# Reading x once in a decoder layer: the modulated input turned by TensorE, and one-pass decay exponents

**Profile.** The page is one execution under the profiler, slowest core; times in us unless marked ns, Lnnn a source line. Parts: engine busy times, 40 slices in busy tenths (PEclk is TensorE's granted clock), DMA queues, the critical chain, the costliest instruction groups (busy, mean ns, idle before and its releaser), DMA issues.

```text
span 957.8 us, 10753 instructions; the slowest of 8 cores (956.6 to 958.1 us)
## 1 busy us (share of the span) xinstructions
PE 855.2 (89%) x3834; PEld 568.8 (59%) x3834; DVE 848.1 (89%) x1086; ACT 580.7 (61%) x828; POOL 11.3 (1%) x7
## 2 busy tenths in 40 slices
PE   3767778997998898979999799999997999999987
PEld 1545556784565477968875456555553555655553
DVE  7888898899799999988889889988889989888898
ACT  1311212644544554647677598887776878977874
POOL 0000000000000000000000000000004000000000
PEclk9998889887999999999998788998999889988889
DMA  8999999999999999999999999999999999999994
GB/s 277 339 339 335 337 339 340 341 340 331 344 341 336 311 340 333 332 346 338 329 339 344 342 332 344 339 340 337 344 344 332 340 339 346 347 341 344 334 332 144
DMA packets 47209, 317.88 MB, mean 332 GB/s; under 512 B 5331, under 2 KB 5653, under 8 KB 10672
## 3 DMA queue, kind: packets, MB, share of 16 engines
q1 hardware_dynamic: 45506, 311.32, 95.4%
q10 hardware_dynamic: 1651, 5.89, 2.0%
HBM read 316.40 MB, written 0.52 MB: 331 GB/s over the span
## 4 chain that ended last, share of the span: by engine, by line
DMA 37%; PE 34%; DVE 22%; ACT 4%; issue 3%; SPq 0%; ACTq 0%; DVEq 0%
PE ps L1173 33%; DMA ring<-w_stream 24%; DMA ring<-w_ada_t 10%; DVE wL L865 8%; DVE ring L873 7%; ACT wH L606 2%; DMA ring<-w_first 1%; DVE wLmore L865 1%; DVE zL L1052 1%; DMA vecs<-vec 1%; ACT u2f L810 1%; DVE wsum L1018 0%; DVE kA L971 0%; PE ps L1462 0%; DVE mk L1012 0%
## 5 line engine op out<-in xcount | busy, mean ns | idle before, releaser
L865 DVE TENSOR_TENSOR wL<-ring,wH 128x1024 fp32r<-128x1024 f32 (+1 forms) x230 | 269.0, 1211 | 52.9 <-ACT wH L606 52.0
L606 ACT ACTIVATE wH<-ring 128x1024 fp32r<-128x1024 f32 (+1 forms) x230 | 232.3, 1046 | 114.8 <-DMA ring<-w_stream 89.3
L873 DVE CUSTOM_DVE_ANT_0 ring<-ring,csil 128x2048 f32<-128x2048 f32 x96 | 218.1, 2286 | 10.4 <-DMA ring<-w_ada_t 10.2
L1173 PE MATMUL ps<-uH,wH 128*128 128x512 f32 x208 | 90.8, 436 | 45.1 <-DVE uL L920 26.3
L865 DVE TENSOR_TENSOR wLmore<-ring,wHmore 128x1024 fp32r<-128x1024 f32 x68 | 85.5, 1300 | 7.1 <-ACT wHmore L606 7.0
L1173 PE MATMUL ps<-uH,wL 128*128 128x512 f32 x208 | 89.3, 429 | 0.0
L1173 PE MATMUL ps<-uL,wH 128*128 128x512 f32 x208 | 89.2, 429 | 0.0
L606 ACT ACTIVATE wHmore<-ring 128x1024 fp32r<-128x1024 f32 x68 | 69.8, 1061 | 18.7 <-DMA ring<-w_stream 11.4
L865 DVE TENSOR_TENSOR wLmore<-more,wHmore 128x1024 fp32r<-128x1024 f32 x64 | 75.2, 1217 | 6.4 <-ACT wHmore L606 6.1
L1173 PE MATMUL ps<-wHmore,u2H 128*66 128x512 f32 x176 | 74.7, 424 | 6.6 <-DVE wLmore L865 6.6
L1173 PEld LDWEIGHTS ps<-uH,wH 128*128 128x128 f32 x208 | 42.5, 205 | 63.3 <-issue 31.0
(11 more groups left out here) (222 smaller groups left out, 1500.8 us busy)
## 6 DMA issues: line engine op xcount, KB each, us to landing
ring<-w_stream SPq DMA_DIRECT2D x137, 1024.0 KB, 14.7
ring<-w_ada_t SPq DMA_DIRECT2D x96, 1024.0 KB, 12.5
more<-w_stream SPq DMA_DIRECT2D x48, 1024.0 KB, 19.6
ring<-w_first SPq DMA_DIRECT2D x8, 912.0 KB, 12.9
xk<-x_t SPq DMA_DIRECT2D x16, 256.0 KB, 13.6
xn<-x_nat ACTq DMA_DIRECT2D x4, 1024.0 KB, 11.0
ring<-w_stream SPq DMA_DIRECT2D x8, 512.0 KB, 20.4
out<-outf SPq DMA_DIRECT2D x2, 256.0 KB, 2.0
```

Of the source, the lines that this page charges most:

```text
L606: A_(split_half(i)[0][:, 0:size], raw, ACT.Copy).then_inc(S["w_hi"], 1)
L865: V.tensor_tensor(lo[:, 0:size], raw, hi[:, 0:size].bitcast(F32), ALU.subtract)\
L873: V.tensor_tensor_reduce(out=slot[:], in0=slot[:], in1=csil[:], scale=1.0, scalar=0.0, op0=ALU.mult, op1=ALU.add, accum_out=mod[:, i:i + 1])\
L1173: return nc.tensor.matmul(out_, lhsT, rhs, start=first, stop=last, skip_group_check=True)
```

**Starting point.**

- time, median of 3: 963.83 us
- profiled execution's own time: 959.88 us
- span of its slowest core (core 4): 958.1 us
- TensorE busy: 845.8 us (88%)
- VectorE busy: 846.9 us (88%)
- ScalarE busy: 577.8 us (60%)
- bytes moved, mean rate: 317.88 MB, 332 GB/s
- chain that ended last: transfers 47%, VectorE 34%, TensorE 11%, ScalarE 4%, issue 4%
- mean granted TensorE clock, die 0 and die 1: 0.916 and 0.937

**Reference program.**

```python
u = x * (1.0 + sc1) + sh1                  # sc1, sh1 from silu(c) @ w_ada + b_ada
proj = u @ w_in                            # keys, queries, values of 4 GLA and 8 attention heads
log_a = jax.nn.log_sigmoid(gate_logits) / GLA_TAU
b = jnp.cumsum(log_a)                      # decay exponents of the GLA heads; scores use exp(b_t - b_s)
o_g = scores @ v_g                         # GLA heads, v_g = u @ w_vg
o_a = p @ v_a                              # attention heads, v_a = u @ w_va, p = softmax(q k + band)
x = layer_norm(ALPHA * x + (1.0 + g1) * y, ...)
```

**Modification.** The read of x as rows is gone. After the last key head TensorE turns the modulated input u, held in rounded halves uH and uL, block by block by a product with the identity ("turn"), and ScalarE copies it out of PSUM into `un` ("turn_e"). z is formed from `un`, so that the scale, the shift and the row sums of A go away. The residual's 66 rows of x are read late ("x_own"). The logarithmic decays `la` are split into rounded halves, and the exponents over the history are two one-pass products each instead of one f32 product. A copy and a masking move from VectorE to ScalarE, and the attention bias changes sign, so that a negation goes away.

```diff
@@ plan
+            if (j, part) == (AH - 1, 1):
+                base.extend(("turn", k) for k in range(4))
             fill()
     for part in range(8):                       # query group 0
-        if part == 4:
-            base.append(("x_nat", 0))
+        base.extend(("turn_e", k) for k in range(2 * part, 2 * part + 2))
+        if part >= 6:
+            base.append(("la_split", part - 6))
+        if part < 6:
+            base.extend(("turn", k) for k in range(2 * part + 4, 2 * part + 6))
         fill()
-        (1, 0): [("qevac", 0), ("expo", 0)], (1, 1): [("qT", 0), ("expe", 0)], (1, 2): [("qTe", 0), ("expo", 1)],
+        (1, 0): [("qevac", 0), ("expo", 0), ("la_split", 2)], (1, 1): [("qT", 0), ("expe", 0)],
+        (1, 2): [("qTe", 0), ("expo", 1), ("la_split", 3)],
-        (3, 0): [("qevac", 2), ("gmask", 3)], (3, 1): [("qT", 1)], (3, 2): [("qTe", 1), ("rowsum", 0)],
-        (3, 3): [("rot_q", 0), ("rowsum_e", 0)], (4, 1): [("qevac", 3)]}
-    X_NAT_AT = [(2, 0), (3, 0), (4, 0)]
+        (3, 0): [("qevac", 2), ("gmask", 3)], (3, 1): [("qT", 1)], (3, 2): [("qTe", 1)],
+        (3, 3): [("rot_q", 0)], (4, 1): [("qevac", 3)]}
-    base += [("z", 3 * KT), ("grow_e", 3)]
+    base += [("z", 3 * KT), ("x_own", 0), ("grow_e", 3)]
@@ ScalarE
+                elif step == "la_split":
+                    act.wait_ge(S["la_ready"], 1)
+                    act.wait_ge(S["turn_done"], 13)
+                    A_(laH[:, i, 0:T]..., la[:, :, i * P:(i + 1) * P], ACT.Copy).then_inc(S["la_high"], 1)
-                elif step == "x_nat":
-                    act.wait_ge(S["w_used"], used_up("ka", AH - 1))
-                    act.wait_ge(S["uw_ready"], 2)
-                    act.dma_start(xn[:, i, :], x_nat[i]).then_inc(S["xn_in"], 16)
+                elif step == "turn_e":
+                    act.wait_ge(S["uw_ready"], 2)
+                    act.wait_ge(S["turn_done"], i + 1)
+                    A_(un[:, i, :], bank(TURN_BANK[i % 4]), ACT.Copy).then_inc(S["un_ready"], 1)
+                elif step == "x_own":
+                    act.wait_ge(S["z_done"], 3 * KT)
+                    act.dma_start(xo[:], x_own).then_inc(S["own_in"], 16)
+                elif step == "gkey":
+                    A_(KS[:, i, LEVELS, :], kG[:, i, 0:Q], ACT.Copy).then_inc(S["kc_ready"], 1)
+                elif step == "gmask":
+                    for s in range(TT):
+                        A_(A[:, s, i, :], ps[:, HIST_BANK[i % 2], s * Q:(s + 1) * Q], ACT.Copy,
+                           scale=vecs[:, V_HIST + s:V_HIST + s + 1]).then_inc(S["hist_masked"], 1)
-                        if i < KT:
-                            A_(zt[:, i % 3, :], bank(Z_BANK[i % 2], P, 4 * Q), ACT.Copy, scale=sc1p[:, k:k + 1])
-                        else:
-                            A_(zt[:, i % 3, :], bank(Z_BANK[i % 2], P, 4 * Q), ACT.Identity, scale=sc1p[:, k:k + 1],
-                               bias=mod[:, SHIFT1 + k:SHIFT1 + k + 1])
+                        A_(zt[:, i % 3, :], bank(Z_BANK[i % 2], P, 4 * Q), ACT.Copy).then_inc(S["z_moved"], 1)
@@ VectorE
+                elif step == "la_split":
+                    V.tensor_tensor(laL[:, i, 0:T]..., la[:, :, i * P:(i + 1) * P], laH[:, i, 0:T]..., ALU.subtract)
-                    V.tensor_copy(KS[:, h, LEVELS, :], kG[:, h, 0:Q]).then_inc(S["ks_step"], 1)
-                    V.tensor_tensor(A[:, :, h, :], scores, history, ALU.mult).then_inc(S["hist_masked"], 1)
-                    V.tensor_scalar(astat[:, i, 0:1], astat[:, i, 0:1], -1.0, None, ALU.mult)
-                    if i < KT:
-                        V.scalar_tensor_tensor(out=zt[:, i % 3, :], in0=rs[:], scalar=mod[:, SHIFT1 + i:SHIFT1 + i + 1],
-                                               in1=zt[:, i % 3, :], op0=ALU.mult, op1=ALU.add)
@@ TensorE
+                elif step == "turn":
+                    if i >= 4:
+                        pe.wait_ge(S["un_ready"], i - 3)
+                    for s in range(TT):
+                        to, rows = ps[:, TURN_BANK[i % 4], s * P:(s + 1) * P], slice(s * P, (s + 1) * P)
+                        mm(to, uH[:, i, rows], identR[:], True, False)
+                        last = mm(to, uL[:, i, rows], identR[:], False, True)
+                    last.then_inc(S["turn_done"], 1)
                     for r in range(TT):
-                        last = mm(bank(HIST_EXP_BANK[i % 2]), la[:, r, cols], spanH[:, r, :], r == 0, r == TT - 1)
+                        mm(bank(HIST_EXP_BANK[i % 2]), laH[:, i, r * P:(r + 1) * P], spanH[:, r, :], r == 0, False)
+                        last = mm(bank(HIST_EXP_BANK[i % 2]), laL[:, i, r * P:(r + 1) * P], spanH[:, r, :], False,
+                                  r == TT - 1)
-                elif step == "rowsum":
-                        last = mm(bank(RS_BANK, P, 4 * Q), ones[:], A[:, s]..., s == 0, s == TT - 1)
-                        last = mm(bank(Z_BANK[i % 2], P, 4 * Q), xn[:, s, k * P:(k + 1) * P],
+                        last = mm(bank(Z_BANK[i % 2], P, 4 * Q), un[:, k, s * P:(s + 1) * P],
                                   weight[:, s].rearrange("p h t -> p (h t)"), s == 0, s == TT - 1)
```

More of the change, by code:

```diff
@@ L346, with build @@
 ADA_RANK = {i: r for r, i in enumerate(ADA_ORDER)}
-def build(nc, x_t, x_nat, c_in, pos_rows, w_first, w_stream, w_ada_t, w_gate, vec, tok_rows, span_win,
+def build(nc, x_t, x_own, c_in, pos_rows, w_first, w_stream, w_ada_t, w_gate, vec, tok_rows, span_win,
           win_mask, band_bias, eye, folds, ln_sel, ln_rows, gnorm_rows, out):
@@ L367, in build @@
     lnA = sb("lnA", [P, 2, KT], F32)
-    sc1p = sb("sc1p", [P, KT], F32)
     sc2p = sb("sc2p", [P, KT], F32)
     ident = sb("ident", [P, P], F32)
+    identR = sb("identR", [P, P], F32R)
     halo_first = sb("halo_first", [Q, Q], F32)
@@ L391, in build @@
     posi = over("posi", [P, T], I32, 104)
-    spanH = over("spanH", [P, TT, T], F32, 108)
+    spanH = over("spanH", [P, TT, T], F32R, 108)
     spanW = over("spanW", [Q, SETS, Q], F32, 116)
@@ L403, in build @@
     c_row = over("c_row", [P, D], F32, 72)
-    xn = over("xn", [P, TT, D], F32, 0)
+    un = over("un", [P, KT, T], F32, 0)
+    xo = over("xo", [Q, D], F32, 0)
     EW = over("EW", [P, GH, SETS, Q], F32, 32)
@@ L408, in build @@
     QS = over("QS", [P, GH, SETS, Q], F32, 48.5)
+    laL = over("laL", [P, GH, SETS * Q], F32R, 40.25)
+    laH = over("laH", [P, GH, SETS * Q], F32R, 48.5)
     qw = over("qw", [P, GH, Q], F32, 56.75)
@@ L414, in build @@
     A = over("A", [P, TT, GH, Q], F32, 108)
-    rs = over("rs", [P, GH * Q], F32, 112.25)
     PT = [over(f"PT{g}", [P, TT, GH, Q], F32, 113.5 + 4.25 * g) for g in range(2)]
@@ L451, in build @@
     ps = nc.alloc_psum_tensor("ps", [P, 8, T], F32)
-    names = """c_in const_in eye_in pos_in gate_in span_in mask_in gnorm_in tok_in xn_in row_in out_done
+    names = """c_in const_in eye_in pos_in gate_in span_in mask_in gnorm_in tok_in own_in eye_ready turn_done un_ready row_in out_done
         span_ready
@@ L458, in build @@
         glr_ready kg_ready ka_ready swap_ready rot_step pos_step table_ready
-        logit_done abs_ready nexp_ready softp_ready la_ready
+        logit_done abs_ready nexp_ready softp_ready la_ready la_high la_low
         uw_ready q_ready qt_done qt_ready qrot_step hist_exp_done win_exp_done eh_ready ew_ready warm_ready
-        sg_ready ks_step hist_done win_done hist_masked win_masked win_step
-        s_done biased neg_ready p_exp p_recip p_ready tr_done pt_ready
-        rs_done rs_ready z_done z_scaled z_ready zh_ready zl_ready
+        sg_ready ks_step kc_ready hist_done win_done hist_masked win_masked win_step
+        s_done biased p_exp p_recip p_ready tr_done pt_ready
+        z_done z_moved zh_ready zl_ready
         o_ready osq_ready orms_ready orstd_ready o_step ot_done oh_ready ol_ready
@@ L526, in build @@
     HIST_BANK, WIN_BANKS = [0, 1], [(2, 3), (4, 5)]
-    S_BANK, PT_BANK, RS_BANK, Z_BANK = [4, 5], [2, 3], 1, [0, 1]
+    S_BANK, PT_BANK, Z_BANK = [4, 5], [2, 3], [0, 1]
+    TURN_BANK = [0, 1, 2, 3]
     VG_BANK, VA_BANK = 4, 2
@@ L619, in _ @@
                 elif step == "keys":
+                    act.wait_ge(S["eye_in"], 32)
+                    A_(identR[:], ident[:], ACT.Copy).then_inc(S["eye_ready"], 1)
                     act.wait_ge(S["w_used"], used_up("first", KT - 1))
@@ L646, in _ @@
                     A_(flat, flat, ACT.Ln, bias=vecs[:, V_ONE:V_ONE + 1]).then_inc(S["softp_ready"], 1)
+                elif step == "la_split":
+                    act.wait_ge(S["la_ready"], 1)
+                    act.wait_ge(S["turn_done"], 13)
+                    A_(laH[:, i, 0:T].rearrange("p (s f) -> p s f", s=TT), la[:, :, i * P:(i + 1) * P], ACT.Copy)\
+                        .then_inc(S["la_high"], 1)
                 elif step == "swap":
@@ L685, in _ @@
                            bank(WIN_EXP_BANKS[i % 2][half], P, 4 * Q), ACT.Exp).then_inc(S["ew_ready"], 1)
+                elif step == "gkey":
```

(83 more changed lines are left out.)

10 lines of the change are left out of this document (removed).

**Estimate beforehand.** The prediction took the kernel as bound by its transfers where the change acts (317.88 MB at a mean of 332 GB/s). 963.8 us less 11.0 for the saved read plus 2.5 given back made about 955.3 us, range 950 to 961.

**Effect.** The kernel needs nearly the same time, 0.49% more.

The changed kernel takes 966.44 us (median of 15 runs; 964.71 the lowest) against 961.88 us for the kernel before on the same chip: a ratio of 1.0049 with a 95% interval of 1.0032 to 1.0066. It is slower by about 4.7 us, where 955.3 us was forecast.

The account below looks back on a forecast made before the run.

Parts of the forecast that it names:

- the saved read: Weight stream: four reads of 1024 KB removed, one of 66 rows added; 3.65 MB less, 11.0 us, all on the path.
- The giving back: Between 270 and 320 us, VectorE almost full: 2 to 3 us of saved transfer time turn into waiting for a ring slot.
- A turned product: TensorE gains 128 products of 128 columns at 58 ns each: about 7.4 us, perhaps 10 with larger weight loads.
- TensorE was to end where it was: TensorE's added products and halved exponents balance; it runs only a few us late around 240 to 260 us.
- the halved exponents: TensorE, exponents over the history: halving gives back about half of 14.4 us.
- the ring of weights: Five slots of 1 MB, some 15 us, hide TensorE's lateness of a few us around 240 to 260 us.
- VectorE's large relief: Comes only in the z steps after 338 us; VectorE loses 16 operations of 487 ns (7.8 us) and four of 422 ns.
- The way to the other side that was named: 16 turned blocks alternate TensorE and ScalarE in in-order queues; 1 us late weights each, no catch-up by 320 us: 969 us.

**Why the prediction was wrong.**

The forecast was 955.3 us, faster by 0.9%; the time was 966.4 us, slower by 0.5%. The main cause is the turning on TensorE: 128 products with the identity, 111 ns each at full clock, 96 of them in the first six query steps, which were already paced by the weight stream, and 32 just before. Left out, the kernel's ratio to the one before is 0.9916 in place of 1.0049, 12.8 us less; with half of the products it is 0.9981. A second cause keeps the saved read from paying: in the stretch that holds the read the transfers were only just the limit.

Point by point:

- The saved read was put at 11.0 us (3.65 MB less), all of it on the path, with 2 to 3 us given back because VectorE is full. The bytes were right (317.88 to 314.24 MB). The giving back was mis-sized. With nothing changed in the old kernel but these reads, left out for one late read of 66 rows, the ratio is 0.9999 (0.9973 to 1.0025), so all of it was given back. On a core at high clock the transfers then stood still for 7.2 us of the 90 us from 240 to 330 us, 2.7 us before; on a core whose clock was 0.82 there it was 12.6 us, with TensorE busy for 88.1 of 90 us. Before, a transfer share of 0.99 to 1.01 stood beside a VectorE at 9.8 to 9.9 of 10 us (280 to 310 us). The likely reading is that two limits lie on top of each other, so that taking from one gains only the distance to the other; no run lightened VectorE in that stretch alone to test it.
- A turned product was put at 58 ns, so the turning at 7.4 us, perhaps 10. It is 111 ns and 14.2 us at full clock, and 133 ns and 17 us at the 0.81 of core 3. The 58 ns came from 69 products in 4.00 us, of which 65 have a stationary operand of 66 columns and 4 are smaller; from start to start those with 66 columns take 61 ns. The turned pieces have 128, and their weight loads were recorded with 192 ns where those with 66 columns have 137 ns. The Trainium skill, page TensorE: Matmul & The Clock Gate, section LDWEIGHTS (loading the stationary operand), says that a load grows with the columns of the stationary operand; these rows agree. Its section Back-to-back issue gap gives about 81 ns for a load and a product of 128 columns in a stream; in this kernel, whose operands are four bytes wide, the trace has 111 ns.
- TensorE was to end where it was, because the halved exponents give back 7 us, with a few us of lateness in between that the ring of weights hides. This is the step that decided, and it failed at the ring. The total did come out: on core 4 TensorE was busy for 845.8 us before and 842.4 us after (mean clock 0.938 and 0.956). But the sum over TensorE hid the place: the turning falls into query steps of 1.37 us, which it lengthens to 3.13 us, while the stream brings half a slot in 1.5 us; the exponents come after it. The ring holds 15 us of stream, yet on core 4 the transfers stood still for 9.0 us from 240 to 270 us, where it had been 0.3 us, and without the turning it is 0.3 us again. Between TensorE and the ring lie four buffers for the split weights, of half a slot each, and ScalarE and VectorE, which work in order; that these, and not the ring, set how much lateness is hidden is read from the waits, and no run changed their number. VectorE was idle for 10.4 of 20 us from 240 to 260 us on core 4 (5.1 before), and it had no room to make that up: it is 98 to 100% busy from 260 to 320 us. The exponents did become shorter (32 products at about 233 ns, 7.5 us, in place of 14.4 us), but that gave nothing that could be measured without the turning (0.9929 with f32 products, 0.9916 with one-pass products).
- VectorE's large relief was expected in the z steps. It is the one part that seems to pay. With the turning left out and the old exponents kept, what is left of the change is the missing read, the lighter VectorE steps, the row sums of A that TensorE no longer makes (2.8 us) and the steps moved to ScalarE; its ratio is 0.9929, against 0.9999 for the missing read alone. The difference of 0.7% is 6.7 us; 7.8 us of VectorE work went out of the first sixteen z steps, and 3.6 us elsewhere (masking, copies and negations). These two ran on different chips. On one chip the kernel without the turning (0.9916) and the old one without the reads (0.9999) differ by 0.8%. No run took the lighter steps by themselves, so the share of each stays open.
- The way to the other side that was named (turned blocks that alternate between TensorE and ScalarE and make the weights late, 1 us each, 969 us) had the right place and nearly the right time, but the time by luck: the amount of work did it and not the hand-over. With all hand-overs kept and half of the products gone, half of the loss was gone.

Taken together, in per cent of the old time: the missing read 0.0, the rest of the change without exponents and turning about -0.7, the one-pass exponents about -0.1, the turning about +1.3. That these add up to +0.5 is no check, since each is the difference of two neighbouring ratios. What was measured twice is the turning (1.33 with one-pass exponents, 1.57 with f32 ones) and the exponents (-0.13 without the turning, -0.37 beside it); each has an uncertainty of 0.2 to 0.4.

Open is why single cores are later than the others. In the profiled execution of the changed kernel cores 4 and 5, with a clock of 0.97 and 0.94 in 240 to 260 us, ended at 960.0 and 962.1 us; cores 0 to 3, 6 and 7, at 0.81 and 0.82 there, ended at 963.4 to 968.4 us. In the old kernel TensorE paused on all cores in the 10 us from 230 us (3.7 to 5.6 of 10 us busy); in the changed one it is busy for all of them on those six. The clock is not the main cause of the loss: from 240 to 270 us the transfers stood still for 9.0 and 10.8 us on cores 4 and 5 and for 10.2 to 12.3 us on the six. Core 3 also ran from 800 to 900 us at 0.78 with TensorE full. So did a core of the old kernel without the row reads, so that stretch is not owed to the turning. How much of the 4.7 us comes by way of the clock stays open.

**What to carry to other kernels.**

Where an engine and the transfers are both above 98% in a stretch, price a saving as the smaller of the two reliefs, and look at the next limit first. Work that is added to an engine has to be summed over the steps into which it goes, against the pace of the stream in those steps and the number of buffers between that engine and the stream; a total over the kernel, with a relief that comes later, does not show whether the stream will wait. Take the cost of a small product from a row with the same stationary width as well as the same moving width.

**What the runs showed of the hardware.**

Products of 128 columns on a 128-column stationary operand in four-byte operands ran at one in 111 ns at full clock, with the load of each of them new; with 66 stationary columns it was one in 61 ns (core 4 of the kernel before, 483.84 to 484.93 us, 18 products). With 512 moving columns on 128 stationary ones it was one in about 233 ns (265.35 to 266.98 us of the changed kernel).

In the changed kernel six of the eight cores have a stretch with a granted clock of 0.81, besides 1.0 (the 2.4 GHz level). On core 3 it stood there from 200 to 250 us, with TensorE busy throughout, and the transfer share then fell to 0.31:

```profile
220.00:230.00 10.00, 10.00 (x40) 8.32 (x39) 9.33 (x10) 2.81 (x4) 0.00 (x0) 0.81 1.00 336
240.00:250.00 10.00, 10.00 (x61) 8.27 (x61) 3.50 (x3) 4.50 (x7) 0.00 (x0) 0.81 0.85 276
250.00:260.00 10.00, 10.00 (x62) 8.36 (x62) 4.15 (x4) 6.76 (x12) 0.00 (x0) 0.83 0.31 109
```

It is neither the lower level, 1.2 GHz, nor the upper one. The Trainium skill, page TensorE: Matmul & The Clock Gate, section Seeing it yourself, names a peak-current limiter that takes a whole die to 13/16 of 2.4 GHz; 13/16 is 0.8125, and the rows agree with that figure. They do not agree with the whole die: from 210 to 230 us cores 6 and 7 stood at 0.81 while cores 4 and 5 of the same die stood at 1.00. At 0.81 a turned product took 133 ns in place of 111, and a query step with two turned blocks 3.65 us in place of 3.13.
